# The dots of a hybrid encoder step: float32 products on quadrants become three float32r products on row halves

## Chip, cores and metric

The kernel runs on one core of a Trainium2 chip. The metric is the device time of one execution in microseconds. Before the change it is 1404.43 us (median of 3 runs, 1404.4 to 1405.95).

## What is computed

One inference step of a two-layer encoder, for a prompt of 1024 tokens and a sample of 64 tokens with 256 cached keys. Each layer projects the normed input with one matrix, whose columns feed sparse attention (8 query heads on 2 kv heads, width 64), a token indexer (4 heads of width 64 with one shared key, called the indexer below), retention (4 heads of width 128) and two gates; then comes the output projection. The dots of the title are these two products of queries and keys over 64 dimensions:

```
rel    = relu(einsum('bqhd,bsd->bqhs', q_indexer, k_indexer))      # score = sum_h rel * weight_h, then the top 256 keys
logits = einsum('bqngd,bqknd->bqngk', q, k_selected) * 64 ** -0.5  # softmax over the selected keys
```

Everything is float32. The scores decide which keys are selected, so the dots have to be precise.

## The kernel before

**Steps.** A layer is ten chunks of work: the indexer (projection 324 columns wide), four retention heads (512), the gate (512), two attention chunks, one for each kv head with 4 query heads (384), and two output halves (512). A chunk runs over nine tiles of tokens: tiles 0 to 7 are 128 prompt tokens each, tile 8 is the sample. A step is one tile of one chunk, and each engine's program is written out as a loop over steps with four quarters in each. In iteration `i` TensorE projects step `i + 1`, a quarter of the contraction at a time, and in each quarter then does `middle(i - 1, q)`, the later work of the step before (dots of the heads that `dots_at` gives for the quarter, turns of probabilities, value products). In quarter 2 it turns (transposes) the rotated queries and keys of step `i` into a PSUM bank, `("q", i)`. The other engines follow the same loop in order; every engine executes its own list in the order written, and semaphores tie them.

**Projections.** They are already split: an operand x is held as a high half in float32r (a rounded float32) and a low half x - high, also float32r, and a product is high x high + high x low + low x high (L1086, L1087, L1089). The weight slots `w_hi` and `w_lo` hold 16 slices of 128 x 512, eight for the chunk that is being projected and eight for the next. ScalarE makes the high halves, GpSimd (POOL) the low ones.

**Dots.** `dot_keys` (L1091 to L1119) uses plain float32. Keys and queries are stored transposed with the 64 dimensions of an even head on partitions 0 to 63 and of an odd head on 64 to 127; the keys are on both halves. A head's dot is two matmuls, one for 64 queries each, so that two heads fill the four quadrants of the array. The indexer's results go to a ring of two PSUM banks, attention's to a ring of three; prompt tile t has (t + 1) x 128 keys, in parts of up to 512 columns. The two heads of a pair write different banks.

**What follows the dots.** In the indexer's chunk ScalarE takes each bank through a relu (L1490) and VectorE weighs it into the score (`weigh_relus`, L1841 and L1844), with a small memset (L1851) after the last head. The score is then searched by VectorE for its threshold bit by bit through the retention chunks (L1870), and turned into masks in the gate's chunk and the first attention step (L1939 to L1951). In attention VectorE adds the mask and takes the row maximum (L2017), ScalarE exponentiates (L1503).

**Queries and keys.** `rope` (VectorE, L1808 to L1825) rotates a step's queries and keys; TensorE turns them in quarter 2; `take_turn` (ScalarE, L1444 to L1451) copies queries and keys out of the bank and frees it. For the sample, `take_cache` (L1458) does this for the cached keys. `middle(g, 0)` on TensorE waits until the bank of `("q", g)` is taken before the first dots of tile g. The bank of a turn belongs to a ring of two, `turns`, which the turns of probabilities use too; the indexer's turns have `out_bank`.

Of the kernel before, what the change touches and what calls it, by code (L numbers as in the profile page):

```python
# [35 lines left out]
P = 128  # L36
D = 1024
KT = D // P
# [473 lines left out]
def build(nc, x_prompt, x_sample, cache_k_a, cache_v_a, cache_kidx_a, state_s_b, c_prompt, c_sample,  # L512
# [4 lines left out]
    with ExitStack() as ctx:  # L517
# [18 lines left out]
        keys = sb("keys", [P, NKEYS])  # L536
        queries = sb("queries", [P, 2, GROUP // 2, P])
# [143 lines left out]
        turn_taken = [sem(f"turn_taken{n}") for n in range(RB)]  # L681
        idx_turned = sem("idx_turned")
# [48 lines left out]
        def ring_of(g):  # L731

            return att_logits if kind(g) == "att" else logits

# [310 lines left out]
        def _(pe):  # L1045
# [47 lines left out]
            def dot_keys(i, q):  # L1093
# [15 lines left out]
                for h, p in heads:  # L1109
                    a, m = parts[p]  # L1110
                    rows_ = slice(HD * (h % 2), HD * (h % 2) + HD)
                    key, at = dots_unit(g, h, p)
                    pair = 0 if kind(g) == "att" and t == SAMPLE else h // 2
# [4 lines left out]
                    if p != shared_part(g) or h >= 2:  # L1118
                        ring.filled(ins, key)  # L1119
# [176 lines left out]
        def _(act):  # L1296
# [124 lines left out]
            def take_turn(g):  # L1421
# [20 lines left out]
                each = src[:, 0:256].rearrange("p (h n) -> p h n", n=P)  # L1442
                if t < SAMPLE:
                    nc.scalar.activation(queries[:, HILO[g] % 2], each, ACT.Copy)  # L1444
                elif kind(g) == "idx":
                    nc.scalar.activation(queries[:, HILO[g] % 2].rearrange("p h (c n) -> p h c n", n=DEC),
                                         each[:, :, 0:DEC].unsqueeze(2).to_broadcast([P, 2, 2, DEC]), ACT.Copy)
# [856 lines left out]
```

## Time and profile before

| | us |
|---|---|
| median of 3 runs | 1404.43 |
| profiled execution | 1404.69 |
| its span | 1402.8 |
| TensorE busy | 1357.4 (97%) |
| VectorE busy | 1005.8 (72%) |
| ScalarE busy | 773.2 (55%) |
| GpSimd busy | 404.9 (29%) |

In the page, PE is TensorE and PEld its weight loads, DVE is VectorE, ACT ScalarE, POOL GpSimd, SP the engine that issues most DMAs. The span is what the engines' records cover; the execution's own time is 1.9 us more. A busy share is an average over stages: the indexer's stage of layer 0 lies at about 40 to 138 us, the search in the retention chunks and the masks after it until 428, attention until about 640; layer 1's indexer stage is at about 735 to 816, its attention from 1097 to about 1300. The granted clock of TensorE is 0.994 of full speed on average.

### The profile page before, as it was taken

How to read it: one execution, taken by the hardware profiler on the slowest of the kernel's cores; microseconds unless marked ns; L12 is line 12 of the kernel's file. 1: busy time of each engine (PE TensorE's matmuls, PEld its weight loads, DVE VectorE, ACT ScalarE, POOL GpSimd, SP SyncE). 2: the span in 40 equal slices, each digit the busy share in tenths (PEclk: the TensorE clock that was granted, in tenths of full speed). 3: DMA queues.
4: the chain of work that ended last, by engine and by line, in shares of the span. 5: the costliest groups of instructions: out<-in, count | busy, mean ns of one | idle time of the engine just before them, and what ended most of it. 6: DMA issues, size and time to landing. Idle time of an engine off the chain costs nothing.

```text
span 1402.8 us, 25295 instructions
## 1 busy us (share of the span) xinstructions
PE 1357.4 (97%) x8083; PEld 1034.6 (74%) x8083; DVE 1005.8 (72%) x2967; ACT 773.2 (55%) x1894; POOL 404.9 (29%) x382
## 2 busy tenths in 40 slices
PE   6999999999999999999998999999999999999997
PEld 2865777788888667667887577878888866766786
DVE  0686999999997555642398789999999855465225
ACT  2545666666415675674454566666642566567422
POOL 3741324434431001001287114433443100100100
PEclk9999999999999999999999999999999999999999
DMA  8743343112132112213252111211213211222325
GB/s 299 247 124 122 96 132 112 55 52 63 51 88 67 43 47 73 65 63 124 90 185 70 41 34 37 56 46 52 63 31 94 78 44 37 71 70 66 117 84 171
DMA packets 126536, 121.30 MB, mean 86 GB/s; under 512 B 35368, under 2 KB 95624, under 8 KB 126408
## 3 DMA queue, kind: packets, MB, share of 16 engines
q1 hardware_dynamic: 125952, 119.58, 28.3%
q8 instruction: 67, 1.10, 0.3%
q14 instruction: 61, 0.50, 0.1%
q10 hardware_dynamic: 456, 0.13, 0.0%
HBM read 93.02 MB, written 26.64 MB: 85 GB/s over the span
## 4 chain that ended last, share of the span: by engine, by line
PE 55%; DVE 33%; issue 5%; POOL 2%; DMA 2%; ACT 2%; DVEq 0%; ACTq 0%; SPq 0%; POOLq 0%
DVE U L1870 12%; PE proj L1086 10%; PE proj L1087 10%; PE proj L1089 9%; PE turn L1063 8%; PE logit L1116 6%; PE out_bank L1146 5%; DVE turned L1825 2%; PE spare L1116 2%; DVE by_cos_sin L1810 2%; DVE by_cos_sin L1808 2%; DVE probsT_more L1943 2%; DVE probsT_more L1947 1%; POOL h_lo L1648 1%; PE spare L1049 1%
## 5 line engine op out<-in xcount | busy, mean ns | idle before, releaser
L1086 PE MATMUL proj<-w_hi,h_hi 128*128 128x512 f32 (+2 forms) x1440 | 575.3, 400 | 1.2 <-POOL h_hi L1648 0.6
L1087 PE MATMUL proj<-w_lo,h_hi 128*128 128x512 f32 (+2 forms) x1440 | 536.3, 372 | 0.0
L1089 PE MATMUL proj<-w_hi,h_lo 128*128 128x512 f32 (+2 forms) x1280 | 478.1, 374 | 0.0
L1642 POOL TENSOR_TENSOR w_lo<-w_raw,w_hi 128x512 fp32r<-128x512 f32 (+2 forms) x160 | 202.6, 1267 | 714.8 <-ACT w_hi L1334 714.5
L1086 PEld LDWEIGHTS proj<-w_hi,h_hi 128*128 128x128 f32 x1440 | 272.8, 189 | 52.6 <-issue 17.5
L1087 PEld LDWEIGHTS proj<-w_lo,h_hi 128*128 128x128 f32 x1440 | 273.0, 190 | 31.1
L1089 PEld LDWEIGHTS proj<-w_hi,h_lo 128*128 128x128 f32 x1280 | 241.1, 188 | 37.2
L1870 DVE TENSOR_SCALAR_CACHE_REDUCE U<-score,cand 128x384 bf16<-128x384 f32 x310 | 223.0, 752 | 2.2
L1116 PE MATMUL logit<-keys,queries 64*64 64x512 f32 (+4 forms) x880 | 123.8, 515 | 3.3 <-ACT U L1490 2.5
L1469 ACT ACTIVATE probsT_more<-turn 128x384 f32<-128x384 f32 (+3 forms) x150 | 73.2, 491 | 93.6 <-PE turn L1063 92.7
L1334 ACT ACTIVATE w_hi<-w_raw 128x512 fp32r<-128x512 f32 (+2 forms) x160 | 94.9, 594 | 11.8 <-DMA w_raw<-in_w_in_dram 11.8
L1063 PEld LDWEIGHTS turn<-ident,U 128*128 128x128 f32 x514 | 58.2, 140 | 49.1 <-issue 34.2
L1658 POOL TENSOR_TENSOR rstd<-means,minus_half 128x3 f32<-128x3 f32 (+2 forms) x42 | 32.1, 764 | 215.5 <-DVE means L1998 148.8
L1503 ACT ACTIVATE U<-U,neg_max 128x384 f32<-128x384 f32 (+7 forms) x102 | 78.0, 764 | 16.7 <-DVE neg_max L2026 16.2
L1063 PE MATMUL turn<-ident,U 128*128 128x128 f32 x514 | 84.5, 282 | 2.7 <-DVE U L2064 1.7
L1522 ACT ACTIVATE U<-score,cand 128x896 bf16<-128x896 f32 x62 | 64.6, 1043 | 33.6 <-DVE cand L1908 33.6
L2017 DVE CUSTOM_DVE_ANT_0 U<-logit,score 128x512 f32<-128x512 f32 (+3 forms) x70 | 38.6, 560 | 59.0 <-PE logit L1116 58.5
L1825 DVE TENSOR_TENSOR turned<-by_cos_sin 128x256 f32<-128x256 f32 (+1 forms) x126 | 71.4, 567 | 9.7 <-issue 0.2
L1808 DVE TENSOR_TENSOR by_cos_sin<-rows,cos_b 128x256 f32<-128x256 f32 (+1 forms) x108 | 53.3, 494 | 30.9 <-ACT rows L1395 28.0
L1146 PE MATMUL out_bank<-probsT_more,U 128*64 128x256 f32 (+1 forms) x468 | 72.6, 377 | 0.0
L1522 ACT ACTIVATE probsT_more<-score,cand 128x1024 bf16<-128x1024 f32 x62 | 70.4, 1136 | 0.0
L1669 POOL TENSOR_SCALAR U<-U,probs_last,rstd 128x128 f32<-128x128 f32 x72 | 64.2, 899 | 0.0
(210 smaller groups left out, 2064.6 us busy)
## 6 DMA issues: line engine op xcount, KB each, us to landing
w_raw<-in_w_in_dram SPq DMA_DIRECT2D x80, 256.0 KB, 3.3
probsT_more<-in_w_ada_dram SPq DMA_DIRECT2D x64, 256.0 KB, 3.7
score<-in_w_ada_dram SPq DMA_DIRECT2D x32, 256.0 KB, 5.1
w_raw<-in_w_out_dram SPq DMA_DIRECT2D x32, 256.0 KB, 3.1
U<-in_x_prompt_dram SPq DMA_DIRECT2D x12, 512.0 KB, 4.4
ret_dram<-U SPq DMA_DIRECT2D x24, 192.0 KB, 2.1
gates_dram<-U SPq DMA_DIRECT2D x18, 256.0 KB, 2.2
score<-ret_dram SPq DMA_DIRECT2D x18, 256.0 KB, 2.9
```

Of the source, the lines that this page charges most:

```text
L1063: ins = nc.tensor.transpose(ring.bank(key)[:, n * P:(n + 1) * P], piece, ident[:])
L1086: nc.tensor.matmul(out, h_hi[:, k, tile], hi, start=(k == 0), stop=False)
L1087: ins = nc.tensor.matmul(out, h_hi[:, k, tile], lo, start=False, stop=(t == SAMPLE and k == KT - 1))
L1089: ins = nc.tensor.matmul(out, h_lo[:, k, tile], hi, start=False, stop=(k == KT - 1))
L1116: ins = nc.tensor.matmul(ring.bank(key)[out_, at:at + m], queries[rows_, HILO[g] % 2, pair, out_], keys[rows_, k0 + a:k0 + a + m], start=T ...
L1146: ins = nc.tensor.matmul(out_bank[HD * pair:HD * pair + HD, 0:P * heads_of(g) // 2], v, p_, start=(kb == 0), stop=(kb == nblk - 1))
L1334: nc.scalar.activation(w_hi[:, s % WS, 0:w], w_raw[:, n % RAWS, 0:w], ACT.Copy).then_inc(w_hi_ready, 1)
L1522: nc.scalar.activation(tested[n % 2][:, 0:valid_keys(t)], scores(t)[:, 0:valid_keys(t)], ACT.Sign, bias=cand[:, col:col + 1].bitcast(F32) ...
L1642: nc.gpsimd.tensor_tensor(w_lo[:, s % WS, 0:w], w_raw[:, n % RAWS, 0:w], w_hi[:, s % WS, 0:w].bitcast(F32), ALU.subtract).then_inc(w_lo_re ...
L1808: do(nc.vector.tensor_tensor(by_cos[:, 0:w].rearrange("p (h n) -> p h n", n=half), src.rearrange("p (h n) -> p h n", n=half), cs, ALU.mult))
L1825: signal(nc.vector.tensor_tensor(turned[:, ro % 2, 0:w], by_cos[:, 0:w], by_sin[:, 0:w], ALU.add), rope_done, ro + 1)
L1870: ins = nc.vector.tensor_scalar(found[:, n % 2, 0:valid_keys(t)], s, cand[:, j:j + 1].bitcast(F32) if b else 0.0, extra(t), ALU.is_ge, ALU ...
```

## The change

The float32 copies of keys and queries become float32r high halves (`keys_hi`, `queries_hi`), still written by ScalarE, which no longer frees the bank. New are low halves, which VectorE makes by subtracting the high half from the bank: `lower_turn` and `lower_cache`, called in quarter 3 behind `weigh_relus` and ahead of `row_maxima`. The subtraction that comes last frees the bank. Low halves lie in columns 384 to 511 of weight slots, which are unused in chunks at most 384 columns wide. `dot_split` makes three products per head (high x high, low query x high key, high query x low key), over all 128 queries at once, for two heads at a time, the heads in turn within each term. A part's width is rounded up to 128 columns. `split_weights` gets waits so that a slot isn't overwritten before its last reader.

```
@@ in dot_keys (TensorE)
-                for h, p in heads:
-                    a, m = parts[p]
-                    rows_ = slice(HD * (h % 2), HD * (h % 2) + HD)
...
-                    for half in (0, 1):
-                        out_ = slice(HD * half, HD * half + HD)
-                        ins = nc.tensor.matmul(ring.bank(key)[out_, at:at + m], queries[rows_, HILO[g] % 2, pair, out_],
-                                               keys[rows_, k0 + a:k0 + a + m], start=True, stop=True)
+                for n in range(0, len(heads), 2):
+                    dot_split(g, heads[n:n + 2], parts, k0)
+
+            def dot_split(g, heads, parts, k0):
...
+                for term in range(3):
+                    for h, p in heads:
+                        a, m = parts[p]
+                        m = -(-m // P) * P
+                        rows_ = slice(HD * (h % 2), HD * (h % 2) + HD)
...
+                        q_hi = queries_hi[rows_, HILO[g] % 2, pair, :]
+                        q_lo = queries_lo(g)[1 if packed else pair][rows_]
+                        k_hi = keys_hi[rows_, k0 + a:k0 + a + m]
+                        k_lo = keys_lo(g, (k0 + a) // P, m // P)[rows_]
...
+                        ins = nc.tensor.matmul(out, q_lo if term == 1 else q_hi, k_lo if term == 2 else k_hi,
+                                               start=(term == 0), stop=(term == 2))
@@ split_weights (ScalarE)
+                if C % NCH in (RET0 + 1, OUT1) and s % KT in (0, 1, 5):
+                    last_reader = step_of(C // NCH, C % NCH - 2, {0: SAMPLE - 2, 1: SAMPLE - 1, 5: SAMPLE}[s % KT])
+                    ring_of(last_reader).wait_full(act, last_logit(last_reader))
@@ take_turn (ScalarE)
+                nc.scalar.activation(keys_hi[:, blk * P:(blk + 1) * P], src[:, 256:384], ACT.Copy)
                 if t < SAMPLE:
-                    nc.scalar.activation(queries[:, HILO[g] % 2], each, ACT.Copy)
+                    ins = nc.scalar.activation(queries_hi[:, HILO[g] % 2], each, ACT.Copy)
...
-                ring.take(nc.scalar.activation(keys[:, blk * P:(blk + 1) * P], src[:, 256:384], ACT.Copy), ("q", g))
+                ins.then_inc(halves_high, 1)
@@ VectorE
+            def lower_turn(g):
...
+                dve.wait_ge(halves_high, HILO[g] + 1)
+                do(nc.vector.tensor_tensor(keys_lo(g, blk, 1)[:, 0, :], src[:, 256:384],
+                                           keys_hi[:, blk * P:(blk + 1) * P].bitcast(F32), ALU.subtract))
+                if t < SAMPLE or kind(g) == "idx":
+                    n = P if t < SAMPLE else DEC
+                    for pair in (0, 1):
+                        for c in range(0, P, n):
+                            part = slice(c, c + n)
+                            ins = nc.vector.tensor_tensor(low[pair][:, part], each[:, pair, 0:n], high[:, pair, part],
+                                                          ALU.subtract)
...
+                take(turns_of(g), ins, ("q", g))
...
+                    if q == TURN_QUARTER + 1 and kind(i) in ("idx", "att"):
+                        lower_turn(i)
+                        if has_cache_turn(i):
+                            lower_cache(i)
```

## Rows read from the trace of the kernel before

**Rows 1.** The page: busy time by engine, and the shares of the chain by engine.

```profile
PE 1357.4 (97%) x8083; PEld 1034.6 (74%) x8083; DVE 1005.8 (72%) x2967; ACT 773.2 (55%) x1894; POOL 404.9 (29%) x382
PE 55%; DVE 33%; issue 5%; POOL 2%; DMA 2%; ACT 2%; DVEq 0%; ACTq 0%; SPq 0%; POOLq 0%
```

**Rows 2.** The chain by line: layer 1's attention (1105 to 1290 us), its search (900 to 1000).

```profile
by line: PE turn L1063 24.9%; PE out_bank L1146 16.6%; PE logit L1116 13.5%; PE proj L1086 12.2%; PE proj L1087 12.0%; PE proj L1089 10.7%; PE spare L1116 6.9%; issue 1.3%; ACT probs_last L1503 0.8%; ACT probsT_more L1469 0.6%; ACT U L1469 
...
by line: DVE U L1870 46.4%; issue 9.9%; DVE by_cos_sin L1810 7.4%; DVE turned L1825 6.2%; DVE by_cos_sin L1808 5.1%; DVE U L1964 3.6%; DVE probs_last L1992 3.2%; DVE U L1984 2.9%; DVE rej L1884 2.8%; DVE probs_last L1994 2.8%; DVE cand L190
```

**Rows 3.** A window in attention: length, each engine's busy us (instructions), TensorE's clock, DMA.

```profile
1100.00:1200.00 100.00, 98.82 (x759) 70.00 (x757) 58.03 (x199) 64.43 (x172) 9.46 (x9) 1.00 0.18 49
```

**Rows 4.** Line L1116, the dots: records by the bank that they write, duration in ns.

```profile
L1116 PE MATMUL logit<-keys,queries x880: 269/589/641, 69.5 to 1291.2; 64*64 64x512 f32 x84, 64*64 64x384 f32 x38, 64*64 64x128 f32 x26, 64*64 64x256 f32 x20
...
L1116 PE MATMUL spare<-keys,queries x272: 269/533/641, 436.1 to 1291.2; 64*64 64x512 f32 x64, 64*64 64x256 f32 x32, 64*64 64x384 f32 x24, 64*64 64x128 f32 x16
```

**Rows 5.** The chain in order, layer 1's indexer: start, us; pairs of 384, 512, 128, 256 columns.

```profile
762.49 0.81 PE logit L1116 x8
...
768.36 1.02 PE logit L1116 x8
...
780.85 0.38 PE logit L1116 x8
...
788.73 0.59 PE logit L1116 x8
...
804.71 0.23 PE proj L1089
```

**Rows 6.** Groups by line and shape: busy us, mean ns, idle before.

```profile
L2047 DVE TENSOR_TENSOR score<-turn,U 128x256 f32<-128x256 f32 x32 | 13.6, 423 | 24.1 <-PE turn L1063 23.9
...
L2078 DVE TENSOR_TENSOR h_lo<-turn,h_hi 128x512 fp32r<-128x512 f32 x16 | 11.0, 689 | 20.2 <-ACT h_hi L1583 20.2
```

**Rows 7.** Timeline of VectorE and TensorE, layer 1's indexer: start and duration in us.

```profile
788.02 2.24 DVE L1844 SCALAR_TENSOR_TENSOR score<-U,w_idx,score 128x512 f32<-128x512 f32 x3 [1.27 <-ACT U L1490]
...
790.92 0.11 DVE L1851 MEMSET score<- 64x64 f32 x1
790.97 0.49 DVE L1808 TENSOR_TENSOR by_cos_sin<-proj,cos_b 128x320 f32<-128x320 f32 x1
791.37 0.48 DVE L1810 TENSOR_TENSOR by_cos_sin<-proj,sin_b 128x320 f32<-128x320 f32 x1
...
790.16 1.09 PE L1116 MATMUL logit<-keys,queries 64*64 64x512 f32 x8
```

**Rows 8.** The same view in layer 0's indexer.

```profile
86.12 0.19 DVE L2129 TENSOR_REDUCE ada_sums<-turn 128x8 f32<-128x32 f32 x1
...
99.17 0.11 DVE L1851 MEMSET score<- 64x64 f32 x1
...
98.98 1.09 PE L1116 MATMUL logit<-keys,queries 64*64 64x512 f32 x8
```

**Rows 9.** The same view where layer 0's attention stage begins: VectorE, ScalarE, TensorE.

```profile
427.52 0.49 DVE L1825 TENSOR_TENSOR turned<-by_cos_sin 128x320 f32<-128x320 f32 x1
428.04 0.55 DVE L1939 TENSOR_SCALAR_CACHE_REDUCE probsT_more<-score,cand 128x320 f32<-128x320 f32 x1
...
428.92 0.27 ACT L1451 ACTIVATE keys<-turn 128x128 f32<-128x128 f32 x1
...
433.43 0.49 PE L1063 MATMUL turn<-ident,turned 128*128 128x128 f32 x3
```

**Rows 10.** The same view in an attention step of layer 1.

```profile
1152.12 0.28 ACT L1451 ACTIVATE keys<-turn 128x128 f32<-128x128 f32 x1
...
1153.19 0.43 DVE L2037 TENSOR_TENSOR score<-score,inv_sum 128x256 f32<-128x256 f32 x1
...
1154.34 0.88 PE L1063 MATMUL turn<-ident,U 128*128 128x128 f32 x6
...
1156.34 1.09 PE L1116 MATMUL logit<-keys,queries 64*64 64x512 f32 x8
```

More of the change, by code:

```diff
@@ L535, in build @@
         w_raw = sb("w_raw", [P, RAWS, 512])
-        keys = sb("keys", [P, NKEYS])
-        queries = sb("queries", [P, 2, GROUP // 2, P])
+        keys_hi = sb("keys_hi", [P, NKEYS], F32R)
+        queries_hi = sb("queries_hi", [P, 2, GROUP // 2, P], F32R)
+        index_low = nc.alloc_sbuf_tensor_at("index_low", [P, P], F32R, offset=nc._sbuf_addr_for_side(None) + 816 * 4)
         probs_last = sb("probs_last", [P, 1024])
@@ L681, in build @@
         turn_taken = [sem(f"turn_taken{n}") for n in range(RB)]
+        halves_high = sem("halves_high")
+        cache_high = sem("cache_high")
         idx_turned = sem("idx_turned")
@@ L1457, in take_cache @@
                     ring_of(j).wait_full(act, last_logit(j))
-                turns.take(nc.scalar.activation(keys[:, SAMPLE_KEYS:SAMPLE_KEYS + PAST],
-                                                turns.bank(("cache", g))[:, 0:PAST], ACT.Copy), ("cache", g))
+                src, at = turns.bank(("cache", g))[:, 0:PAST], slice(SAMPLE_KEYS, SAMPLE_KEYS + PAST)
+                nc.scalar.activation(keys_hi[:, at], src, ACT.Copy).then_inc(cache_high, 1)
             def take_probs(n):
@@ L2027, in row_maxima, with lower_cache @@
                                                        -ATT_SCALE, None, ALU.mult), neg_ready, n + 1)
+            def lower_turn(g):
+                t = lct(g)[2]
+                blk = t if t < SAMPLE else SAMPLE_BLOCK
+                src = turns_of(g).bank(("q", g))
+                each = src[:, 0:256].rearrange("p (h n) -> p h n", n=P)
+                high, low = queries_hi[:, HILO[g] % 2].bitcast(F32), queries_lo(g)
+                dve.wait_ge(halves_high, HILO[g] + 1)
[8 more added lines that the diff above has]
+                                                          ALU.subtract)
+                            if (pair, c + n) != (1, P):
+                                do(ins)
+                else:
+                    ins = nc.vector.tensor_tensor(low[1].rearrange("p (h n) -> p h n", n=DEC),
+                                                  each[:, :, 0:DEC], high[:, 0, :].rearrange("p (h n) -> p h n", n=DEC),
+                                                  ALU.subtract)
+                take(turns_of(g), ins, ("q", g))
+            def lower_cache(g):
+                dve.wait_ge(cache_high, sum(1 for k in HILO if k <= g and has_cache_turn(k)))
+                take(turns, nc.vector.tensor_tensor(keys_lo(g, PT_, 2),
+                                                    turns.bank(("cache", g))[:, 0:PAST].rearrange("p (b n) -> p b n", n=P),
+                                                    keys_hi[:, SAMPLE_KEYS:SAMPLE_KEYS + PAST].bitcast(F32)
+                                                    .rearrange("p (b n) -> p b n", n=P), ALU.subtract), ("cache", g))
             def scale_gate(g):
```

32 lines of the change are left out of this document (24 added, 8 removed).

## The prediction, made before the changed kernel was built

> **What bounds the kernel now.** I read the page's busy shares first: TensorE is busy for 97% of the span, VectorE for 72%, ScalarE for 55%, and the chain of waits is 55% TensorE and 33% VectorE [rows 1]. So the bound changes hands, and the next view is the chain by stage. In layer 1's attention stage it consists of TensorE's turns, value products, dots (logit and spare, 20%) and projections; in the search stage of the retention chunks it is VectorE's counting pass L1870 with its neighbours [rows 2]. The windows agree: in the attention stage TensorE is busy 98.8 of 100 us, VectorE only 58 [rows 3]. What a faster dot is worth is therefore read in the attention stage, what VectorE's new work costs is read where VectorE stands at the end of a chain: the indexer's stage and the first steps of the attention stage. The change leaves the search passes alone, and they pass a shift on unchanged.
>
> **The dots on TensorE.** The trace has 880 + 272 = 1152 records of dots [rows 4], 8 for each pair of heads and part of the keys (two heads, two output halves, two records for one float32 product): 144 pairs. By the tiling, an attention chunk (4 of them) has 12 pairs of 512 columns, 5 of 384, 4 of 256 and 4 of 128; an indexer stage (2) has 12 of 512, 4 of 384, 2 of 320 (384 after the change), 2 of 256 and 2 of 128. The chain shows what a pair takes from its start to the next group's: 1.02 us for 512 columns, 0.81 for 384, 0.59 for 256, 0.38 for 128 [rows 5]. From 384 to 512 columns that is 0.21 us for 128 columns, four passes at 2.4 columns per ns (0.213 us); what is left is a fixed 0.165 us. All four quadrants run together in that time.
>
> After the change a pair is six float32r products, three on each row half. A float32r product is one pass: 0.23 us for 512 columns in the projections [rows 5], which is 0.213 plus 0.016. If the two halves run beside each other as the quadrants do now, a pair costs 0.165 + 3 x (columns/2400 + 0.016): 0.855 for 512, 0.69 for 384, 0.53 for 256. For 128 columns no row has a float32r product so narrow. From below it is 0.053 + 0.016 a term; from above I take the 512-column row, 0.23 a term (a pair of 0.86). I take 0.10 a term, nearer to the low end, because the columns themselves are few and only the loading of the next weights can stretch it; the pair is then 0.465, more than now. In the attention stages, 48 x 0.165 + 20 x 0.12 + 16 x 0.06 - 16 x 0.085 = 7.9 + 2.3 + 1.0 - 1.4 = **9.8 us saved**, all of it on the path there [rows 2, 3]. Without any overhead per term it would be 38400 columns x 1/2400 = 16.0 us; with 128 columns at the upper end it is 9.8 - 16 x 0.39 = 3.6.
>
> The trace shows the overlap of row halves for float32 only [rows 5]; by that row nothing is lost between them. The Trainium skill (TensorE: Matmul & The Clock Gate, section "Why this matters for your kernels") reports for four row tiles at 512 columns a speedup of 3.07 and not 4; were the halves to overlap at that share, three terms would take about 0.83 us and the pair as much as now. That is the third rival below.
>
> **VectorE's new operations.** Each of the 54 indexer and attention steps gets three subtractions of 128 columns (the two sample tiles of the indexer five, those of attention two), and 6 cache subtractions of 256 columns. Their nearest rows read PSUM and SBUF as they do: 0.689 us for 512 columns, 0.423 for 256 [rows 6], so 0.29 for 128; operations that don't wait for each other follow 0.08 us sooner than they end (L1808 at 790.97, L1810 at 791.37, each 0.49 long) [rows 7]. Three take 0.21 + 0.21 + 0.29 = 0.71 us, the sample's five 0.9, the cache's 0.42. Together some 45 us of VectorE, of which only what ends late costs anything. Bounds: 0.6 us (128 columns at the slope alone, 0.13 each, with 0.08 between) and 1.3 us (three at the 256-column row).
>
> **Where they end late, first place: the indexer.** `lower_turn(i)` is issued in quarter 3 behind `weigh_relus(i-1, 3)`, and TensorE's first dots of tile i (`middle(g, 0)`, which waits for the turn's bank to be taken) now wait for it. Before, ScalarE took the turn ahead of quarter 3's relus. So the chain of a step becomes dots, relus, all weighings of the tile before, mask memset, subtractions, next dots. In layer 1 for i = 6: the three weighings from 788.02, the memset until 791.03, first dots at 790.16 [rows 7]. The subtractions would start at 790.98 and end at 791.69: a gap of 1.53 us. The same reading at i = 3, 4, 5, 7 and 8 of layer 1 gives 1.72, 0.93, 1.06, 1.22 and 1.7. In layer 0, i = 5 gives 0.96 (memset until 99.28, dots at 98.98) [rows 8], i = 6, 7, 8 give 1.33, 1.21 and 1.78; at i = 4 the subtractions fit ahead of the dots, but put off L2129 (86.12), for which TensorE's hidden turn waits, by 0.65 [rows 8]. Sum: 8.2 + 5.9 = 14.1 us. Gaps add up, because each step's weighings are started by its own dots. Against this each chain has its dots shortened (two to four pairs a step, 0.12 to 0.165 each): -4.1. At the end of layer 1's stage VectorE, which bounds from there, is 1 us less late than TensorE. **Cost 9.0 us** in both layers (6 to 13 by the bounds of the three subtractions).
>
> In steps 0 to 2 VectorE idles for 0.7 us ahead of its rope and no dots follow: nothing.
>
> **Second place: the entry of the attention stage.** VectorE comes late from the masks. Before, it went from rope of tile 0 (ends 428.01) straight into the last mask (L1939 of 320 columns, 428.04) and then rope of tile 1, whose turn TensorE makes at 433.43 [rows 9]. Now `lower_turn` stands between: it waits for TensorE's turn and ScalarE's two copies, which end at 429.19 [rows 9], and takes 0.71, so the mask starts at 430.0, 1.95 us later. The turn of tile 1 was ready 0.1 before it was made: 1.85 us, **3.7 for both layers**. Bounds: 3.0 and 4.8.
>
> **The other attention steps.** ScalarE's copies end at 1152.40 and the next dots start at 1156.34 [rows 10]: 3.9 us, in which VectorE is done with maxima and gate scaling at 1153.62, so that the subtractions end about 1154.35. The turn's bank is also held longer; quarter 3's turns of probabilities start at 1154.34, and their fifth transpose, 0.4 later, needs that bank [rows 10]. Cost nothing; without that cover it is the second rival. The waits in `split_weights` are for dots finished by then, at most quarter 3's of the iteration before: nothing. ScalarE makes the same copies as before.
>
> **Sum:** +9.0 + 3.7 - 9.8 = +2.9 us. The profiled execution took 1404.69 us (span 1402.8), 0.26 over the median of 1404.43; the change is added to the median: 1407.3.
>
> **Rivals.**
> A: the dots are cheaper than priced. The fixed 0.165 us belongs in part to switching into quadrants, which goes away. If a term costs no overhead and the fixed part falls to 0.10, attention gives 16.0 + 100 x 0.065 = 22.5, the indexer's chains another 2, and the sum is 12.7 - 24.5, about -12; with half of it, -5. It decides from a 512-column pair of 0.80 us on (16.0 from the columns alone then outweigh 12.7). For it: every pair shows the same fixed part, whatever its width. Against: projections have overhead too. Time 1395 to 1401, taken as 1398.
> B: the bank held for VectorE stops TensorE in the attention stage, where VectorE is queued behind maxima. 0.4 us in each of 34 steps are 14 us: 1421. For it: 0.3 us of margin in the step read. Against: VectorE is 42% idle there [rows 3].
> C: the halves overlap only in part, so that a pair costs what it does now. Attention gives nothing and the indexer's chains lose their 4.1: 9.0 + 4.1 + 3.7 = +16.8, 1421. Against it: the quadrants' row.
> D: the halves take turns. A 512-column pair is 0.165 + 6 x 0.23 = 1.55, 0.53 more than now; attention 48 x 0.53 + 20 x 0.41 + 16 x 0.31 + 16 x 0.2 = 42, the indexer's 44 pairs 18, and the waits 16.8: about +76, 1480.
>
> **Numbers.** Forecast 0.48, A 0.25, B 0.12, C 0.08, D 0.07. A difference of 0.2% (2.8 us) is about what a measurement can tell from none. The forecast's own range is 1402 to 1411, a little over half of it beyond 0.2%: slower 0.26, same 0.22. A is faster 0.23, same 0.02; B to D are slower, 0.27. So faster 0.23, same 0.24, slower 0.53. The range leaves out D and the ends of A and B: 1396 to 1426.
>
> **What would show it.** A 512-column pair of six records, starts of the two heads beside each other, 0.86 us to the next group: right; 0.80: A; 1.02: C; 1.55: D. 128-column pairs of over 0.5 mean a narrow product costs more. In the indexer's steps with i from 5 to 8, TensorE's first dots wait for VectorE's subtraction, 1 to 1.7 us each: if they wait under 0.5 the first place is wrong. Between rope of tile 0 and the last mask VectorE idles for about 1.2 us, and the turn of tile 1 waits for rope. If in attention turns of probabilities wait for the subtraction, B is right. The attention chunks should each be 2.5 us shorter. A total under 1401 would say that the gain on TensorE was undersized.

## The result and the profile after

The changed kernel takes 1416.04 us (median of 4 runs, 1413.63 to 1419.26) against 1404.57 for the kernel before (4 runs, 1404.4 to 1405.95): a ratio of 1.0083, 95% interval 1.0071 to 1.0095. It is slower by 11.5 us where +2.9 was forecast. Two later measurements of the same kernel, each with the kernel before beside it, gave 1419.48 and 1418.38. The profiled execution took 1413.63 us with a span of 1411.8, 9.0 more than before.

| us | before | after |
|---|---|---|
| profiled execution | 1404.69 | 1413.63 |
| its span | 1402.8 | 1411.8 |
| TensorE busy | 1357.4 | 1347.5 |
| VectorE busy | 1005.8 | 1041.3 |
| mean granted clock | 0.994 | 0.996 |

Line numbers in this part are those of the changed kernel: dots L1148 (before L1116), turns L1080 (L1063), projections L1103, L1104, L1106, `take_turn` L1478 and L1480, `rope` L1844 to L1861, the weighings L1877 and L1880, the memset L1887, the masks L1975 to L1979, the new subtractions L2073 and L2080. The page of after, busy time by engine and the chain by engine, to be held against [rows 1]:

```profile
PE 1347.5 (95%) x7795; PEld 1067.7 (76%) x7795; DVE 1041.3 (74%) x3135; ACT 773.6 (55%) x1894; POOL 405.8 (29%) x382
...
PE 51%; DVE 35%; issue 6%; ACT 3%; POOL 2%; DMA 2%; DVEq 0%; ACTq 0%; SPq 0%; POOLq 0%
```

TensorE has 9.9 us less work and the span is 9.0 longer, so some 19 us more of the time it waits. VectorE has 35.5 us more (some 45 were estimated, though the prediction's own 0.71 us a step adds up to 40), and its share of the chain rose from 33 to 35%.

**Where the 9.0 us lie.** I took the start of TensorE's projection of every step in both traces and read how much later a step starts after the change. This is worked out from the records of the two traces:

```
stretch                         change in us      forecast
layer 0: indexer                +3.85             +3.9
         entry of attention     +1.97             +1.85
         attention              -2.4              -4.9
layer 1: indexer                +6.15             +5.1
         entry of attention     +1.8              +1.85
         attention              -2.5              -4.9
both: retention, gate, output   +0.3, -0.2, +0.2  0
```

The changes add up to 9.2 us; the first indexer step starts 0.3 earlier in this trace, which leaves 8.9 of the span's 9.0. In the last column the prediction's 9.0 for the indexer is split by layer, with the 1 us that it took off at the end of layer 1's stage. Layer 0's indexer and both entries cost what was forecast, layer 1's indexer costs 1 us more, and attention gives half.

**A pair of dots.** The timeline of TensorE in layer 1's attention, after (start and duration in us), a pair of 512 columns and the group behind it:

```profile
1132.21 0.50 PE L1148 MATMUL spare<-keys_hi,queries_hi 64*128 64x512 f32 x1
1132.21 0.50 PE L1148 MATMUL logit<-keys_hi,queries_hi 64*128 64x512 f32 x1
...
1132.55 0.39 PE L1148 MATMUL logit<-keys_hi,w_lo 64*128 64x512 f32 x1
...
1132.78 0.39 PE L1148 MATMUL logit<-w_hi,queries_hi 64*128 64x512 f32 x1
1133.10 0.55 PE L1080 MATMUL turn<-ident,U 128*128 128x128 f32 x3
```

The two heads of a term start in the same hundredth: the row halves run beside each other in full. The terms follow at 0.23 us (1132.55 to 1132.78), as a projection's products do [rows 5]. But the first takes 0.34 to the second, and the last 0.32 to the turn. So the fixed part is 0.89 - 3 x 0.23 = 0.20 us, some 0.10 at each end. Before the pair took 1.02, so it saves 0.13 and not 0.165. A pair of 384 columns takes 0.72 (before 0.81).

Of the narrow ones two pairs stand next to each other. Same view, two pairs of 128 columns:

```profile
1109.47 0.33 PE L1148 MATMUL logit<-keys_hi,queries_hi 64*128 64x128 f32 x2
1109.63 0.27 PE L1148 MATMUL logit<-keys_hi,w_lo 64*128 64x128 f32 x2
1109.74 0.27 PE L1148 MATMUL logit<-w_hi,queries_hi 64*128 64x128 f32 x2
1109.86 0.28 PE L1148 MATMUL logit<-keys_hi,queries_hi 64*128 64x128 f32 x2
1109.97 0.28 PE L1148 MATMUL logit<-keys_hi,w_lo 64*128 64x128 f32 x2
1110.08 0.28 PE L1148 MATMUL logit<-w_hi,queries_hi 64*128 64x128 f32 x2
1110.29 0.45 PE L1103 MATMUL proj<-w_hi,h_hi 128*128 128x384 f32 x1
```

A term of 128 columns takes 0.11 us (the estimate was 0.10), and both pairs together 0.82. Before, the two adjacent pairs took 0.60 together (from 430.62 to 431.22, for example), less than twice the 0.38 that [rows 5] has for a pair standing alone. The loss is 0.11 a pair.

**TensorE has room in attention that it had not.** The same window as in [rows 3], after:

```profile
1100.00:1200.00 100.00, 97.02 (x680) 77.05 (x679) 70.44 (x234) 63.48 (x169) 11.22 (x10) 1.00 0.18 50
```

TensorE's busy share fell from 98.8 to 97.0 us. Added up over the 18 steps of a layer's attention, from the start of each group of dots to the start of what follows it, the dots went from 39.0 us to 35.6, which is 3.4 less. About 1.0 us of new waits ahead of groups came (0.31 at one step, 0.72 in the sample's, where VectorE's subtractions come late), so that a layer saves 2.4. The sample's, in the timeline of TensorE before and after:

```profile
1266.44 0.63 PE L1063 MATMUL turn<-ident,score 128*128 128x128 f32 x4 [0.34 <-ACT keys L1451]
...
1276.02 0.63 PE L1080 MATMUL turn<-ident,score 128*128 128x128 f32 x4 [1.06 <-DVE w_lo L2080]
```

A turn that writes to the ring of two banks waits for the subtraction that frees a bank: this is rival B's sign.

**The indexer's step.** Timeline of VectorE, ScalarE and TensorE in layer 1's indexer, after, the step that [rows 7] shows before:

```profile
786.13 0.40 ACT L1480 ACTIVATE queries_hi<-out_bank 128x256 fp32r<-128x256 f32 x1
...
787.62 0.35 DVE L1880 SCALAR_TENSOR_TENSOR score<-probs_last,w_idx,score 128x128 f32<-128x128 f32 x1
788.04 0.11 DVE L1887 MEMSET score<- 64x64 f32 x1
788.08 0.22 DVE L2073 TENSOR_TENSOR w_lo<-out_bank,keys_hi 128x128 fp32r<-128x128 f32 x1
788.23 0.47 DVE L2080 TENSOR_TENSOR w_lo<-out_bank,queries_hi 128x128 fp32r<-128x128 f32 x2
788.62 0.48 DVE L1844 TENSOR_TENSOR by_cos_sin<-proj,cos_b 128x320 f32<-128x320 f32 x1
788.75 0.50 PE L1148 MATMUL logit<-keys_hi,queries_hi 64*128 64x512 f32 x2 [0.84 <-DVE w_lo L2080]
```

ScalarE's high halves are ready at 786.53; the subtractions stand behind the weighings and the memset of the tile before and end at 788.70; TensorE's dots start 0.05 later. The view of what TensorE's weight loads waited for names it over the whole of after (us in total, times, longest):

```profile
PEld turn L1080 <- DVE turned L1861: 17.2, 19, 1.7
PEld logit L1148 <- DVE w_lo L2080: 15.8, 10, 2.0
```

The second line is new. Measured by how much later the first dots follow the last product of the projection than they do before the change, the waits are 1.83, 0.83, 0.91, 1.47, 1.14 and 1.66 for i = 3 to 8 of layer 1, and 0.96, 1.49, 1.13, 1.65 for i = 5 to 8 of layer 0.

**The entry.** Timeline where layer 0's attention begins, after, to be held against [rows 9]:

```profile
433.50 0.48 DVE L2080 TENSOR_TENSOR w_lo<-turn,queries_hi 128x128 fp32r<-128x128 f32 x2
434.01 0.55 DVE L1975 TENSOR_SCALAR_CACHE_REDUCE probsT_more<-score,cand 128x320 f32<-128x320 f32 x1
...
438.68 0.48 DVE L1861 TENSOR_TENSOR turned<-by_cos_sin 128x320 f32<-128x320 f32 x1
439.22 0.55 PE L1080 MATMUL turn<-ident,turned 128*128 128x128 f32 x3 [1.35 <-DVE turned L1861]
```

The last mask starts behind the subtractions, and the turn of the next tile waits for a rope that is 1.8 us later.

**What is open at this point.** The steps add up to 9.0 us, the medians to 11.5 and, in the later measurements, to 14 or 15. Four executions of the one changed kernel lie up to 6 us apart, and the longer ones have the lower mean granted clock of TensorE: 1413.63 us at 0.996, 1415.01 at 0.996, 1417.07 at 0.992, 1419.26 at 0.991.

### The profile page after: what moved, and what is told of

It reads as the page before. It is cut to its first block, busy times and chain, and to the rows that moved or that the text cites. A ratio compares the mean times of both kernels' runs of the same rounds, so it can differ in the third digit from the quotient of the medians.

```text
span 1411.8 us, 24887 instructions
## 1 busy us (share of the span) xinstructions
PE 1347.5 (95%) x7795; PEld 1067.7 (76%) x7795; DVE 1041.3 (74%) x3135; ACT 773.6 (55%) x1894; POOL 405.8 (29%) x382
## 3 DMA queue, kind: packets, MB, share of 16 engines
q8 instruction: 65, 1.06, 0.3%
## 4 chain that ended last, share of the span: by engine, by line
PE 51%; DVE 35%; issue 6%; ACT 3%; POOL 2%; DMA 2%; DVEq 0%; ACTq 0%; SPq 0%; POOLq 0%
DVE U L1906 12%; PE proj L1103 9%; PE proj L1104 9%; PE proj L1106 9%; PE turn L1080 8%; PE logit L1148 5%; PE out_bank L1178 5%; DVE turned L1861 2%; DVE by_cos_sin L1846 2%; DVE probsT_more L1979 2%; PE spare L1148 2%; DVE by_cos_sin L1844 2%; DVE probsT_more L1983 1%; DVE score L1880 1%; POOL h_lo L1684 1%
## 5 line engine op out<-in xcount | busy, mean ns | idle before, releaser
L1103 PE MATMUL proj<-w_hi,h_hi 128*128 128x512 f32 (+2 forms) x1440 | 575.1, 399 | 3.0 <-POOL h_lo L1684 2.2
L1104 PE MATMUL proj<-w_lo,h_hi 128*128 128x512 f32 (+2 forms) x1440 | 536.1, 372 | 0.0
L1106 PE MATMUL proj<-w_hi,h_lo 128*128 128x512 f32 (+2 forms) x1280 | 478.1, 374 | 0.0
L1103 PEld LDWEIGHTS proj<-w_hi,h_hi 128*128 128x128 f32 x1440 | 272.6, 189 | 44.4 <-issue 7.6
L1104 PEld LDWEIGHTS proj<-w_lo,h_hi 128*128 128x128 f32 x1440 | 272.9, 189 | 31.1
L1106 PEld LDWEIGHTS proj<-w_hi,h_lo 128*128 128x128 f32 x1280 | 240.9, 188 | 37.1
L1080 PE MATMUL turn<-ident,U 128*128 128x128 f32 x514 | 84.8, 282 | 2.9 <-DVE U L2133 1.6
L1080 PEld LDWEIGHTS turn<-ident,U 128*128 128x128 f32 x514 | 58.0, 140 | 34.1 <-issue 21.8
L1861 DVE TENSOR_TENSOR turned<-by_cos_sin 128x256 f32<-128x256 f32 (+1 forms) x126 | 74.8, 593 | 9.7 <-issue 0.2
L1148 PE MATMUL logit<-keys_hi,queries_hi 64*128 64x512 f32 (+3 forms) x220 | 62.8, 436 | 15.5 <-DVE w_lo L2080 12.5
L1526 ACT ACTIVATE U<-logit 128x512 f32<-128x512 f32 (+4 forms) x66 | 32.9, 533 | 64.0 <-PE logit L1148 64.0
```

The costliest lines, as they stand in the source:

```text
L1080: ins = nc.tensor.transpose(ring.bank(key)[:, n * P:(n + 1) * P], piece, ident[:])
L1103: nc.tensor.matmul(out, h_hi[:, k, tile], hi, start=(k == 0), stop=False)
L1104: ins = nc.tensor.matmul(out, h_hi[:, k, tile], lo, start=False, stop=(t == SAMPLE and k == KT - 1))
L1106: ins = nc.tensor.matmul(out, h_lo[:, k, tile], hi, start=False, stop=(k == KT - 1))
L1148: ins = nc.tensor.matmul(out, q_lo if term == 1 else q_hi, k_lo if term == 2 else k_hi, start=(term == 0), stop=(term == 2))
L1861: signal(nc.vector.tensor_tensor(turned[:, ro % 2, 0:w], by_cos[:, 0:w], by_sin[:, 0:w], ALU.add), rope_done, ro + 1)
```

## The experiments

**1. The attention part alone, and the whole once more.** In the first kernel the indexer's dots are float32 products on quadrants again, with plain copies by ScalarE that free the bank, and its subtractions are gone; attention is as changed.

```
+                if kind(g) == "idx":
+                    dot_plain(g, heads, parts, k0)
+                    return
...
-                    if q == TURN_QUARTER + 1 and kind(i) in ("idx", "att"):
+                    if q == TURN_QUARTER + 1 and kind(i) == "att":
```

> The indexer's dots stay float32 on quadrants with ScalarE freeing the bank, the attention's are changed. Theory 'late subtractions': the indexer's stages cost the change 10 us (3.9 and 6.2 in the step starts), the attention stages' entries 3.6, attention gives back 4.9. So this kernel is at -4.9 + 3.6 = -1.3 against the kernel before: 1403.3, between 1402 and 1405. Rival 'load': what costs is the 45 us of subtractions on VectorE wherever they stand; two thirds of them are in attention, so this kernel keeps about two thirds of the loss, 1410 to 1412.

Measured: 1403.37 us (11 runs, 1402.94 to 1404.24) beside 1404.38 for before, ratio 0.9992 (0.9983 to 1.0001). By the step starts the entries cost 1.8 us each and the attention stages give 2.4 each, as in the whole change. So the attention part by itself is worth -1.2 by its steps and -1.0 measured (1403.3 was expected; the rival had 1410 to 1412), and the loss of the whole change lies in the indexer.

The whole change, unchanged, on the same chip:

> The changed kernel once more, nothing edited, to see its spread. Its four executions so far took 1413.6 to 1419.3 us, with a mean granted clock of 0.996 (1413.6, 1415.0) and of 0.991 to 0.992 (1417.1, 1419.3); the kernel before spread over 1.6 us. Theory 'clock': executions fall into the same two kinds again, those at 0.991 to 0.992 some 3 to 4 us over those at 0.996, and the median lies 1 to 3 us over the profiled 1413.6. Rival 'chance': the new median is within 1 us of 1413.6.

Measured: 1419.48 us (4 runs, 1419.25 to 1419.88), ratio 1.0107 (1.0093 to 1.0121). Its profiled execution starts 2.1 us later by the first indexer step, and layer 1's indexer stage costs 9.1 us more than before instead of 6.15; the other stretches cost what they cost in the first trace. All four executions have a mean clock of 0.990 to 0.993, so that the two kinds and the median of 1 to 3 us over 1413.6 that were expected did not come, nor did the rival's 1 us. The granted clock of layer 1's indexer stage is what differs; the windows of the first trace and of this one:

```profile
720.00:860.00 140.00, 124.95 (x717) 101.30 (x715) 119.20 (x302) 75.80 (x184) 62.70 (x54) 0.98 0.22 59
720.00:860.00 140.00, 125.33 (x697) 100.93 (x695) 116.35 (x287) 72.33 (x178) 60.87 (x52) 0.95 0.23 63
```

The kernel before has 0.98 there too. So the scatter between these two traces sits in this stage and in the 2.1 us ahead of the first step, whose cause is open. In a third trace of the changed kernel (experiment 7, without turns) layer 0's indexer stage takes part as well: it costs 6.4 us instead of 3.85, with a clock of 0.97 from 60 to 180 us instead of 1.00.

**2. The subtractions earlier.** The same three subtractions, issued ahead of quarter 3's weighings instead of behind them.

```
+                    if q == TURN_QUARTER + 1 and kind(i) == "idx":
+                        lower_turn(i)
+                        if has_cache_turn(i):
+                            lower_cache(i)
                     if kind(j) == "idx":
                         weigh_relus(j, q)
```

> Same work as the changed kernel; in the indexer's steps lower_turn and lower_cache are issued ahead of quarter 3's weigh_relus instead of behind it. Theory 'late subtractions': the waits of TensorE's first dots at i = 5 to 8 go (1.0, 1.5, 1.1, 1.7 in layer 0; 0.9, 1.5, 1.1, 1.7 in layer 1: 10.4 us), those at i = 3 and 4 of layer 1 (2.6) stay because tiles 2 and 3 have no dots in quarter 3; a little comes back as weighing that ends later. 8 to 10 us under the changed kernel in the same call. Rival 'load': the same VectorE time, so within 1 us of the changed kernel.

Measured: 1406.76 us (11 runs, 1404.55 to 1409.54), ratio 1.0014 (1.0005 to 1.0023), so 9.3 us less than the whole change in its first measurement and 12.7 less than in the one beside it, where 8 to 10 were expected. By the steps of the two traces the indexer stages are 9.3 us shorter (3.7 over before instead of 13.0); where the rest of the 12.7 lies is open. Timeline of VectorE and TensorE in this kernel, the same step:

```profile
787.21 0.48 DVE L2080 TENSOR_TENSOR w_lo<-out_bank,queries_hi 128x128 fp32r<-128x128 f32 x2
...
787.74 0.19 PEld L1148 LDWEIGHTS logit<-keys_hi,queries_hi 64*128 64x128 f32 x2 [0.25 <-DVE w_lo L2080]
```

The wait is down to 0.25 us with the same work on VectorE. What costs is where the subtractions stand more than their time. The later steps keep up to 0.5 us of wait for the subtractions, one group of dots in each layer waits some 0.6 us longer for ScalarE than before the change, and those at i = 3 and 4 of layer 1 their whole wait, as expected, since no dots of the tile before stand in quarter 3 there.

The second kernel of this pair also puts the first attention step's subtractions into the last mask, behind its scan:

```
                 if sample_step is not None:
                     sum_sample(sample_step)
+                if t == SAMPLE:
+                    lower_turn(step)
                 fence()
```

> As the kernel with early subtractions in the indexer, and at the entry of the attention stage lower_turn is issued inside the last mask (behind its scan L1979), when ScalarE's copies have ended, instead of ahead of the mask. Theory 'late subtractions': rope of tile 1 is then put off by the subtractions' 0.71 us alone and not by the wait as well; each entry costs 0.6 instead of 1.8, so 2.4 us under the kernel with early subtractions. Rival: VectorE's work is the same and the wait was covered, so no difference over 0.5 us.

Measured: 1403.62 us (11 runs, 1402.72 to 1404.79), ratio 0.9995 (0.9986 to 1.0004). The second move is worth 3.1 us by the medians, where 2.4 were expected. The entries cost 0.4 each instead of 1.8. Both moves together bring the whole change even with before. Not all of the loss is gone: layer 1's indexer stage, first to last step, is 87.61 us long instead of 85.50.

**3. The best of both.** Indexer as before, attention changed, its first subtractions in the last mask.

> Indexer dots are one float32 product a head as before; the attention dots are three float32r products; the subtractions of each layer's first attention step stand in the last mask, behind its scan. Theory (what the change costs is the late subtractions, what it gives is 2.4 to 2.5 us of attention in each layer): the two entries no longer pay 1.8 us each but about 0.4, as in the kernel with both moves, so against the 1403.4 of the kernel with the attention part alone about -2.8: 1400.6, which is 3.8 below before. Rival (the two entries' wait is only moved and comes back in the first attention step): 1403.4, no difference from the kernel with the attention part alone.

Measured: 1400.39 us (8 runs, 1399.43 to 1401.36), ratio 0.9972 (0.9961 to 0.9982). This version beats before by 3.9 us; 1400.6 was expected. The entry in its timeline (with the line numbers of this kernel):

```profile
428.00 0.81 DVE L2008 TENSOR_TENSOR_SCAN probsT_more<-probsT_more 128x320 f32<-128x320 f32 x1
428.73 0.27 DVE L2104 TENSOR_TENSOR w_hi<-turn,keys_hi 128x128 fp32r<-128x128 f32 x1
428.91 0.48 DVE L2111 TENSOR_TENSOR w_lo<-turn,queries_hi 128x128 fp32r<-128x128 f32 x2
429.43 0.55 DVE L2014 SCALAR_TENSOR_TENSOR probsT_more<-probsT_more,ties 128x320 f32<-128x320 f32 x1
...
432.81 0.55 PE L1082 MATMUL turn<-ident,turned 128*128 128x128 f32 x3
```

The scan starts ahead of the subtractions, so VectorE no longer stands still for ScalarE's copies, and the subtractions take the 0.7 us that they last, of which each entry pays 0.4 to 0.5.

**4. The indexer part alone.** Attention is as before, with plain copies; the indexer is as changed.

> Attention dots are one float32 product a head as before, with their keys and queries as plain float32 copies; the indexer dots are three float32r products with the subtractions where the changed kernel has them. Theory (step starts of the changed kernel): layer 0's indexer +3.9, layer 1's +6.1, entries 0, attention 0, so before + 10: 1414.4. If the further 2 to 5 us that the executions of the changed kernel lie above its own sum of steps come with TensorE's lower granted clock of layer 1's indexer stage, they are here too: up to 1418. Rival (the indexer's part costs nothing and the loss is a load on all of VectorE and ScalarE): 1404 to 1407.

Measured: 1419.47 us (4 runs, 1415.79 to 1422.1), ratio 1.0107 (1.0091 to 1.0123). That is above the 1414.4 expected and above its upper end of 1418. Layer 0's indexer costs 3.9 us, as expected, but layer 1's 11.7 instead of 6.1. The view of windows (length, then busy us of TensorE, weight loads, VectorE, ScalarE and GpSimd with their instructions, TensorE's granted clock, DMA) of this kernel:

```profile
800.00:805.00 5.00, 4.51 (x22) 3.09 (x22) 3.40 (x8) 1.96 (x4) 0.00 (x0) 0.68 0.24 59
805.00:810.00 5.00, 5.00 (x23) 3.67 (x24) 1.76 (x3) 2.23 (x7) 0.00 (x0) 0.64 0.00 0
```

Here TensorE runs most of the time at 1.2 GHz instead of 2.4, on the work of a step whose dots had waited; there are such stretches at 775, at 800 and at 825 us. In the kernel before the stage has 0.98 from 720 to 860 us, here 0.95. The 5.6 us above the steps' own sum come with it.

**5. Work on VectorE that TensorE waits for.** Three more subtractions into the keys' low place, ahead of the real ones, each waiting for the write of the one before.

```
+                for _ in range(3):
+                    do(nc.vector.tensor_tensor(keys_lo(g, blk, 1)[:, 0, :], src[:, 256:384],
+                                               keys_hi[:, blk * P:(blk + 1) * P].bitcast(F32), ALU.subtract))
+                    fence()
```

> Ahead of the two subtractions of each step three more of the keys' form stand on VectorE, each behind the one before (its wait for its write included about 0.35 us each, 1.05 a step); the result is the same. Theory (only the subtractions that TensorE waits for cost): the 11 late indexer steps and the 2 entries pay 1.05 each, +13.7 over the changed kernel (1416 to 1419): 1430 to 1433, and the attention steps, whose subtractions are ready well ahead, pay next to nothing. Rival (VectorE's load as a whole costs, 1.05 us in each of some 180 steps): +100 or more. Rival (the waits ahead of the indexer's dots end with something else than the subtractions): no change.

Measured: 1451.76 us (4 runs, 1447.7 to 1453.09), ratio 1.0334 (1.032 to 1.0348), 20 more than expected. Both theories missed. (The rival's sum counted 180 steps; there are 54, so it would give 54 x 0.9 = 49.) The 33 us over the changed kernel's 1418 on the same chip lie between the theory's 13.7 and that, so the steps have to decide. TensorE's and VectorE's timeline of this kernel, layer 1's indexer:

```profile
809.57 0.87 DVE L2097 TENSOR_TENSOR w_lo<-out_bank,keys_hi 128x128 fp32r<-128x128 f32 x3
...
811.22 0.80 PE L1148 MATMUL logit<-keys_hi,queries_hi 64*128 64x512 f32 x2 [1.81 <-DVE w_lo L2080]
...
811.81 0.63 PE L1148 MATMUL logit<-keys_hi,w_lo 64*128 64x512 f32 x2
...
812.23 0.63 PE L1148 MATMUL logit<-w_hi,queries_hi 64*128 64x512 f32 x2
```

The three take 0.91 us up to the next, and the late steps' waits grew by 0.95 to 0.98 each, once, as the theory has it, except the first of layer 1 (i = 3), which grew by 1.6. But the dots behind the wait last 1.4 to 1.6 us instead of 0.89: the terms follow at 0.42 and 0.59 instead of 0.23 and 0.34. The granted clock of 60 to 180 us is 0.94 instead of 1.00. The two indexer stages together lose 23 us against the changed kernel where the added waits are 10.5. And attention isn't free: it loses 6.7 us in layer 0 and 7.3 in layer 1, 4.0 and 4.5 of them in the last three steps of the second chunk. The longest wait there is again the sample's turn for the subtraction, 2.05 us instead of 1.06, and a stretch at half clock follows it: from 1313 to 1316 us the granted clock is 0.50. In the kernel of experiment 7 with 16 turns, where layer 1 has no such stretch, that layer loses 5.7, so some 1.6 us of each layer's loss are clock. So rival B's mechanism grows with the load on VectorE.

**6. Two terms instead of three.** The third product is left out (high half of the query by low half of the key), the subtractions stay.

> The third product of each pair (high half of the query by low half of the key) is left out of the computation; everything else, the subtractions too, stays. Theory (TensorE bounds the attention stages, so that all it saves there comes off): third product of a 512-column pair about 0.23 us, of 384 about 0.18, of 128 to 256 0.11 to 0.12; per stage 48 x 0.23 + 20 x 0.18 + 32 x 0.115 = 18.3 us in all for both layers' attention, and in the indexer, where the wait for the subtractions ends last, only the steps before the first late one (2 to 3 us in all): 1416 - 20 = 1396. Rival (VectorE or ScalarE bounds part of the attention steps by now, which is why 3.6 us less dots gave 2.4): less than 12 us in all, 1404 or more.

Measured: 1395.41 us (4 runs, 1393.04 to 1397.49), ratio 0.9932 (0.9917 to 0.9947). 1396 was expected. The attention stages are 8.5 and 8.6 us shorter than in after, of 8.95 and 9.1 that their dots shrank: what TensorE saves there comes off nearly in full, and the rival falls. A pair of 512 columns, two terms, in the timeline of TensorE:

```profile
1123.94 0.50 PE L1148 MATMUL logit<-keys_hi,queries_hi 64*128 64x512 f32 x1
...
1124.28 0.39 PE L1148 MATMUL logit<-keys_hi,w_lo 64*128 64x512 f32 x1
1124.61 0.55 PE L1080 MATMUL turn<-ident,U 128*128 128x128 f32 x3
```

0.67 us in all: 0.34 and 0.33, the fixed part still in the first and the last.

**7. Is it the idle that lowers the clock?** TensorE turns the identity eight times, 0.9 us, into the bank of the coming dots, ahead of the wait. It does so in layer 1's late steps and in layer 0's from the fifth tile on; that fifth tile has hardly a wait, and its turns make the stage 0.8 us longer. Nothing reads the result.

```
+                    if kind(g) == "idx" and t >= (3 if lct(g)[0] else 4):
+                        key = dots_unit(g, 0, 0)[0]
+                        ring_of(g).wait_free(pe, key)
+                        for _ in range(8):
+                            nc.tensor.transpose(ring_of(g).bank(key)[:, 0:P], ident[:], ident[:])
```

> Ahead of the wait for the subtractions, in the late indexer steps (layer 0 from the fifth token tile on, layer 1 from the fourth), TensorE turns the identity 8 times (0.11 us each, 0.9 in all) into the bank that the first dots are to fill; nothing reads the result. Theory (a stretch of TensorE with idle in it is followed by 4 to 8 us at a granted clock of 0.64 to 0.75, and this is why runs of the changed kernel differ by up to 6 us and why the kernel with the indexer part alone came out at 1419.5 instead of 1414.4): the waits of 0.8 to 1.8 us are filled without moving the dots, the granted clock of the stretch from 720 to 860 us is 0.99 or 1.00 instead of 0.95 to 0.98, and the time is 1411 to 1414. Rival (the low stretches have another cause): clock 0.95 to 0.98 there as before and 1416 to 1420, with nothing added either, since the turns fit in the waits. Rival (the turns themselves are in the way, because the bank is not free early enough): +0.5 to 0.9 in each of 11 steps, 1422 to 1430.

> The changed kernel once more, unchanged, beside the two kernels with turns of the identity, on the same chip: 1414 to 1420, with a granted clock of 0.95 to 0.98 from 720 to 860 us.

Measured on one chip: with the turns 1414.71 us (4 runs, 1413.55 to 1415.41, ratio to before 1.0072, 1.0057 to 1.0087), without them 1418.38 (4 runs, 1417.29 to 1419.25, ratio 1.0099, 1.0082 to 1.0116). Adding work to TensorE made the kernel 3.7 us faster, and the two sets of runs don't overlap. 1411 to 1414 was expected. The first four executions of the kernel without turns took 1413.63 to 1419.26: the turns bring it to its own best executions, not below them. Windows of the kernel without the turns:

```profile
775.00:780.00 5.00, 5.00 (x24) 3.92 (x24) 2.57 (x6) 1.09 (x2) 0.98 (x1) 0.66 0.24 59
780.00:785.00 5.00, 4.19 (x30) 3.32 (x27) 3.63 (x11) 2.79 (x8) 1.27 (x1) 1.00 0.00 0
```

and of the kernel with them:

```profile
720.00:860.00 140.00, 130.66 (x762) 106.63 (x761) 119.20 (x299) 75.08 (x183) 63.28 (x54) 0.98 0.22 61
...
775.00:780.00 5.00, 5.00 (x36) 4.17 (x33) 3.05 (x7) 2.90 (x8) 0.38 (x1) 1.00 0.25 59
780.00:785.00 5.00, 4.82 (x35) 3.77 (x34) 4.30 (x13) 1.83 (x5) 1.29 (x1) 1.00 0.05 10
```

The stretch at 775 us is back at full clock. What is left of 0.98 lies at 735 to 740 us (clock 0.66) and 745 to 755 us (0.90 and 0.76), ahead of the first filled step, and the kernel before has two such stretches there too; so the clock of the stage is the 0.98 of before and not the 0.99 to 1.00 that was expected. The waits themselves are filled, not gone: layer 1's stage is 91.68 us long, like the 91.65 of the first trace, and the kernel without turns has 94.77. In layer 0 the two traces differ by another 1.7 us.

The Trainium skill (TensorE: Matmul & The Clock Gate, section "Part 4: PE-mode transpose") says that turns don't count as activity for the clock gate in the way that other matmuls do. By that, turns in the wait would have changed nothing, and the time would have been 1418; the 1414.71 above speaks against it here.

The same with 16 turns, for the longer waits of the kernel with three more subtractions:

> The kernel with three more subtractions in each step (1451.8), with 16 turns of the identity (1.8 us) ahead of the wait in the same late indexer steps as above; nothing reads them. There the wait is 2.0 to 3.6 us long, and the granted clock was 0.94 from 60 to 180 us and 0.94 from 720 to 860. Theory (idle of TensorE costs a second time by the clock): the two indexer stages lose the 0.95 us a step that the three subtractions take and no more, 0.95 x 11 = 10.5 over the changed kernel's; attention stays at +6.8 a layer as in the kernel with three more subtractions; 1413 + 10.5 + 13.6 + 1.9 (entries) = 1437 to 1441, clock 0.99 or more in both stretches. Rival (another cause for the low stretches): 1448 to 1453.

Measured: 1441.83 us (4 runs, 1439.41 to 1444.84), ratio 1.0267 (1.0252 to 1.0283), 9.9 less than the 1451.76 without turns and just above the 1437 to 1441 expected. From 720 to 860 us the clock is 0.98, where 0.99 or more was expected. The window of 60 to 180 us, without the turns:

```profile
60.00:180.00 120.00, 108.32 (x634) 78.45 (x633) 93.58 (x260) 57.65 (x146) 33.88 (x33) 0.94 0.37 112
```

and with them:

```profile
60.00:180.00 120.00, 114.46 (x732) 86.57 (x731) 96.83 (x269) 60.35 (x150) 36.69 (x36) 1.00 0.38 113
```

## Why the prediction came out as it did

It had the side right, faster dots on TensorE and a larger loss to late subtractions; the size is 11.5 us instead of 2.9. The 1416.04 lies inside the wide range of 1396 to 1426, which also takes in most of the rivals, but outside the 1402 to 1411 that the forecast gave itself, and nearer to the 1421 of B and C than to its 1407.3; only the traces tell it from them. The large errors all go the same way, so none made up for another. Step by step:

- **The bound by stage** holds. The search passes hand a shift on within 0.3 us, and in attention a TensorE microsecond is worth 0.95 (experiment 6).
- **The indexer's waits.** Forecast 1.72, 0.93, 1.06, 1.53, 1.22, 1.7 for i = 3 to 8 of layer 1; measured 1.83, 0.83, 0.91, 1.47, 1.14, 1.66. Layer 0's four late steps are within 0.16 us too. That the gaps add up is shown, and so is their cause: the subtractions' place (experiment 2). Of the 9.0 for both stages the discount of 1 us at the end of layer 1's was wrong: it didn't come, and the two stages cost 10.0 by the steps.
- **The entries.** Forecast 1.85 each, measured 1.97 and 1.8. Confirmed by experiment 3, where the move takes 3.0 us off both together by the medians and 2.6 by the steps (2.8 was expected).
- **The attention dots** are the term that was mis-sized: -9.8, measured -4.9. Its parts: the fixed part of a pair is 0.20 us and not 0.165, since three terms keep the slow first and last product (the saving is 0.13 instead of 0.165 at 512 columns, 0.09 instead of 0.12 at 384), and adjacent narrow pairs had paid the fixed part once, which I read as 0.38 each from a pair standing alone [rows 5], while it was 0.30. That makes -6.8 of dots. The other 1.9 are waits.
- **The other attention steps** were put at nothing. They cost about 1.0 us a layer, at single steps and in the sample's. The margin of 3.9 us was read in one step; others have less. Rival B's mechanism, a turn that waits for the subtraction, is seen in the sample's step; all the new waits together are a seventh of its price.
- **The clock** stood in no term. The steps' sum in the first trace, whose clock in the two indexer stages is that of before, is +9.0, and the medians are 2.5 to 6 us above it. By experiments 4, 5 and 7 most of this is TensorE at 1.2 GHz behind the new waits: the two later traces lose 3.0 and 5.6 us more in the indexer stages, at the lower clock. This is the largest part of what the forecast lacks beside the attention term.

Of the rivals, C and D fall with the equal start times of the two heads. The figure that C took from the Trainium skill (TensorE: Matmul & The Clock Gate, section "Why this matters for your kernels", a speedup of 3.07 for four row tiles) would, by the prediction's estimate from it, have meant a pair of about 1.02 us. The trace has 0.89, with 0.23 from term to term, which is what one product alone takes in a projection: for two row tiles nothing is lost here. A falls as well, since it needed 0.80.

How the size comes together: 10.0 (indexer) + 3.8 (entries) - 4.9 (attention) = 8.9, plus the 2.5 to 6 that the medians lie above it, most of it clock, gives 1416 to 1419.

## What to carry to other kernels

A tail step that moves from one engine to another takes over the place in the new engine's queue, not only its own duration: 0.7 us of subtractions behind a tile's weighings cost up to 1.8 us a step, and ahead of them 0.25 in the step shown. Read the fixed part of a grouped product from groups as they stand in the stage to be priced, neighbours included, and read the cover of a "hidden" operation in every kind of step, not in one. And where a change adds a wait to TensorE in step after step, the work behind them may run at the lower clock; where the wait can't be removed, harmless work in it can pay, as the turns did in two kernels here.

## What the runs showed of the hardware beyond that

- Two float32r products on different row halves, each with 128 weight columns, start together, and the next two follow 0.23 us later at 512 columns and 0.17 at 384, as after one product of a projection, and 0.11 at 128. At 512 columns the first and the last of a group cost some 0.10 us each on top, with two terms as with three.
- A wait can be paid twice. In the kernel with three more subtractions the two indexer stages are 23 us longer than in the changed kernel, for 10.5 us of added waits; with turns of the identity in the waits they are 13.3 longer, at a clock of 1.00 and 0.98 instead of 0.94.
- One and the same kernel can spread over 6 us between executions (1413.63 to 1419.26, at a mean clock of 0.996 to 0.991), while the best version, without these waits, spreads over 2 (1399.43 to 1401.36). Which of the waits is followed by the lower clock differs from one execution to the next; what decides it in a single case wasn't settled.
